# A two-layer trunk with mixture of experts: first unit in halves, small loads moved back, router on unnormed rows

## What was changed

The gain of the first norm comes as one row and is spread over the partitions by TensorE. Unit 0 is loaded, split and multiplied in two halves. Of the constants only the identity is loaded first; the lower bounds have a small load and turn of their own; masks, vectors, the rest of the constants and the taps are loaded behind units 3, 5, 8 and 10. TensorE's filler at the start is other and shorter. For the router, unnormed rows are turned, the gain is multiplied into the router, and the row's scale into the difference of the two logits; the experts' rows get their row scale in the split and the gain behind the gather. The gates are made in pass 0, and the empty combination of that pass is left out.

```diff
@@ SyncE
+            sp.dma_start(row[0:1, :], ev_norm_mix[0:1, :]).then_inc(gain_in, 16)
             for t in range(TT):
                 sp.dma_start(h[:, t, :], x[0, t * P:(t + 1) * P, :]).then_inc(x_in[t], 16)
-            sp.dma_start(cst[:, :], const_f32).then_inc(cst_in, 16)
-            for k in range(N_IN):
+            sp.dma_start(cst[:, 0:P], const_f32[:, 0:P]).then_inc(cst_in, 16)
+            for part in range(2):
+                at = slice(UNIT // 2 * part, UNIT // 2 * (part + 1))
+                sp.dma_start(raw[:, 0, at].rearrange("p (r n) -> p r n", r=4),
+                             cols(w_in, IN_COLS[0], 256)[:, 4 * part:4 * (part + 1), :]).then_inc(
+                                 landed[0] if part else first_half, 16)
+            sp.dma_start(low_rows, hgrn_lower_bounds).then_inc(low_in, 16)
+            for k in range(1, N_IN):
                 load(sp, k, cols(w_in, IN_COLS[k], 256))
-                if k == 0:
+                if k == 3:
+                    sp.dma_start(mask_rows, const_masks).then_inc(masks_in, 16)
+                if k == 5:
+                    sp.wait_ge(unit_done, 1)
...
-                if k == 2:
-                    sp.dma_start(mask_rows, const_masks).then_inc(masks_in, 16)
+                if k == 8:
                     sp.dma_start(gnorm_row[:, :], ev_gnorm[0:1, :].to_broadcast([P, P])).then_inc(gnorm_in, 16)
                     sp.dma_start(router[:, :, :], od_router[0].rearrange("(k p) e -> p k e", p=P)).then_inc(router_in, 16)
+                    sp.dma_start(cst[:, P:4 * P], const_f32[:, P:4 * P]).then_inc(cst_in, 16)
+                if k == 10:
                     sp.wait_ge(rows_zeroed, 1)
...
@@ GpSimd
-            load_row(ev_norm_mix[0:1, :])
@@ ScalarE, first unit
-            split_hi(act, 0)
+            for part, (arrived, split) in enumerate(((first_half, first_hi), (landed[0], hi_done))):
+                at = slice(UNIT // 2 * part, UNIT // 2 * (part + 1))
+                act.wait_ge(arrived, 16)
+                act.activation(hi_unit(0)[:, at], raw[:, 0, at], ACT.Copy).then_inc(split, 1)
@@ VectorE, first unit
-            split_lo(dve, 0)
-            turned_lo(0, 4)
+            for part, (ready, done) in enumerate(((first_hi, first_lo), (hi_done, lo_done))):
+                at = slice(UNIT // 2 * part, UNIT // 2 * (part + 1))
+                dve.wait_ge(ready, 1)
+                dve.tensor_tensor(lo_unit(0)[:, at], raw[:, 0, at], hi_unit(0)[:, at].bitcast(F32),
+                                  ALU.subtract).then_inc(done, 1)
+                for j in (2 * part, 2 * part + 1):
+                    turned_lo_bank(0, 4, j)
@@ TensorE, start
+            pe.wait_ge(blank, 2)
+            idle(1)
+            pe.wait_ge(gain_in, 16)
+            for half in range(2):
+                ins = pe.matmul(ps[:, half, :], one_row, row[0:1, 512 * half:512 * (half + 1)], start=True, stop=True)
+            ins.then_inc(gain_spread, 1)
+            idle(1)
             pe.wait_ge(cst_in, 16)
-            spin(4, 0)
             turn_stream(0, 4)
-            spin(8, 0)
+            pe.wait_ge(low_in, 16)
...
+            idle(3)
@@ ScalarE, router
-            squares(3)
...
+            for t in range(TT):
+                act.wait_ge(res_added, 8 + 2 * (t + 1))
+                act.activation(xs[:, t, :], h[:, t, :], ACT.Square, accum_out=ss[:, t:t + 1]).then_inc(sq_done, 1)
+                if t == 0:
+                    for half in range(2):
+                        act.wait_ge(turned, 12 + half + 1)
+                        act.activation(hT[:, 0, 4 * half:4 * (half + 1), :],
+                                       ps[:, half, :].rearrange("p (c n) -> p c n", c=4), ACT.Copy).then_inc(hT_first, 1)
+            for t in range(TT):
+                act.wait_ge(rstd_ready, 6 + t + 1)
+                act.activation(xs_hi[:, t, :], h[:, t, :], ACT.Copy, scale=rstd[:, t:t + 1]).then_inc(xs_split, 1)
@@ VectorE, router
-            norm_rows(3)
-            dve.memset(ps[:, 6:8, :], 0.0).then_inc(moe_ready, 1)
...
-            tick(DENSE - 1)
...
+            rest_of_rows(0)
+            dve.wait_ge(logits_done, 1)
...
+            rest_of_rows(1)
             dve.wait_ge(rank_done, 1)
...
             select(0)
...
+            tick(DENSE - 1)
             for r in range(4):
                 gather_lo(0, r, 0)
@@ TensorE, router
-            spin(9, 0)
-            turn_stream(3, 0)
...
-                ins = pe.matmul(ps[0:E, 4, 0:T], router[:, c, :], xTf[:, c, :], start=c == 0, stop=c == KD - 1)
-            ins.then_inc(logits_done, 1)
-            spin(1, 0)
-            pe.wait_ge(lgT_done, 1)
...
+            for t in range(TT):
+                for half in range(2):
+                    turn_rows(t, half)
+            pe.wait_ge(router_scaled, 1)
+            logits(0)
+            logits(1).then_inc(logits_done, 1)
             spin(3, 0)
             pe.wait_ge(mask_ready, 1)
...
+                            if not own_gather and p == 0 and k < 2 and ch % 2 == 0:
+                                pe.wait_ge(gath_lo, ch // 2 + 1)
...
-                    if k == 3:
+                    if k == 3 and (own_gather or p):
                         combine(p, 0)
```

More of the change, by code:

```diff
@@ L135, in build_program @@
         mhalf = sb("mhalf", [P, 8])
+        low_t = sb("low_t", [P, 4, 3])
         lowm = sb("lowm", [P, 4])
@@ L170, in build_program @@
         dec = [xs[:, 0, :], xs[:, 1, :]]
-        vec_rows = work[0:NV, 0:D]
+        vec_rows = work[0:NV, 5120:5120 + D]
+        low_rows = work[0:3, 4608:5120]
         mask_rows = work[:, 2048:3072]
@@ L191, in build_program @@
         zz = [work[:, 512 * i:512 * (i + 1)] for i in range(4)]
-        xTf = work[:, 0:2048].rearrange("p (c t) -> p c t", c=KD)
+        hT = work[:, 0:2048].rearrange("p (t c n) -> p t c n", t=TT, c=KD)
         moe_s = [work[:, 0:512], work[:, 512:1024]]
@@ L198, in build_program @@
         y_hi, y_lo = act_hi[:, FE - D:FE], act_lo[:, FE - D:FE]
+        blank_tile = selT[:, :].bitcast(F32)
+        one_row = work[0:1, 5636:5764]
         ps = ctx.enter_context(nc.psum_tensor("ps", [P, 8, 512], F32))
@@ L205, in build_program @@
         cst_in = sem("cst_in")
+        gain_in = sem("gain_in")
+        gain_spread = sem("gain_spread")
+        blank = sem("blank")
+        first_half = sem("first_half")
+        first_hi = sem("first_hi")
+        first_lo = sem("first_lo")
         vec_in = sem("vec_in")
@@ L615, in _ @@
                     act.wait_ge(unit_done, k + 1)
-                    act.activation(dec[0][:, 512 * k:512 * (k + 1)], ps[:, k, :], ACT.Sigmoid).then_inc(sig_done, 1)
+                    for m in range(2):
+                        ins = act.activation(dec[0][:, 512 * k + T * m:512 * k + T * (m + 1)],
+                                             ps[:, 2 * m if k == 0 else k, T * m:T * (m + 1)], ACT.Sigmoid)
+                    ins.then_inc(sig_done, 1)
                 if k == 2:
@@ L802, in expert_pass @@
                     c = k // 4
+                    if not own_gather and p == 0 and k == 1:
+                        act.wait_ge(gd_ready, 1)
+                        act.activation(ge[:, :], gd[:, :], ACT.Exp).then_inc(ge_done, 1)
                     if k < 4 * CHUNKS and k % 4 == 1:
@@ L866, in norm_rows, with turned_lo_bank @@
                         at = slice(512 * half, 512 * (half + 1))
-                        dve.scalar_tensor_tensor(xs[:, t, at], h[:, t, at], rstd[:, t:t + 1], row[:, at],
+                        gain = ps[:, half, :] if n == 0 else row[:, at]
+                        dve.scalar_tensor_tensor(xs[:, t, at], h[:, t, at], rstd[:, t:t + 1], gain,
                                                  ALU.mult, ALU.mult).then_inc(xs_ready if n < 4 else fin_ready, 1)
+            def turned_lo_bank(n, b0, j):
+                dve.wait_ge(xh_done, 4 * n + j + 1)
+                dve.tensor_tensor(xT_lo[:, 512 * j:512 * (j + 1)], ps[:, b0 + j, :],
+                                  xT_hi[:, 512 * j:512 * (j + 1)].bitcast(F32), ALU.subtract).then_inc(xl_done, 1)
             def turned_lo(n, b0):
                 for j in range(4):
-                    dve.wait_ge(xh_done, 4 * n + j + 1)
-                    dve.tensor_tensor(xT_lo[:, 512 * j:512 * (j + 1)], ps[:, b0 + j, :],
-                                      xT_hi[:, 512 * j:512 * (j + 1)].bitcast(F32), ALU.subtract).then_inc(xl_done, 1)
+                    turned_lo_bank(n, b0, j)
             def residual(n, banks, last):
@@ L883, in residual @@
                         ins.then_inc(res_added, 1)
+            dve.memset(blank_tile, 0.0).then_inc(blank, 1)
+            dve.memset(one_row, 1.0).then_inc(blank, 1)
             norm_rows(0)
-            split_lo(dve, 0)
-            turned_lo(0, 4)
-            split_lo(dve, 1)
[L889 to L894, removed]
+            for part, (ready, done) in enumerate(((first_hi, first_lo), (hi_done, lo_done))):
```

(120 more changed lines are left out.)

170 lines of the change are left out of this document (96 added, 74 removed).

## What the kernel has to compute

```python
def rmsnorm(x, g):
    return x * lax.rsqrt(jnp.mean(x * x, axis=-1, keepdims=True) + EPS) * g
# layer 0
h = h + even_mixer(rmsnorm(h, ev_norm_mix), w_in, conv_w, lb, gnorm_w, w_out)   # proj = rmsnorm(h) @ w_in first
h = h + swiglu(rmsnorm(h, ev_norm_ffn), w1, w3, w2)
# layer 1
h = h + conformer_conv(rmsnorm(h, od_norm_mix), ...)
h = h + moe_swiglu(rmsnorm(h, od_norm_ffn), w_router, moe_w1, moe_w3, moe_w2)
return rmsnorm(h, final_norm)

def moe_swiglu(hf, w_router, w1, w3, w2):
    logits = hf @ w_router
    top_val, top_idx = lax.top_k(logits, 2)
    gates = softmax(top_val)
    for e in range(8):
        out += dense_gate[:, e:e+1] * ((silu(hf @ w1[e]) * (hf @ w3[e])) @ w2[e])
```

## Where the time went without the edit

| | before |
|---|---|
| median of 3 runs | 1462.98 us (1461.3 to 1463.36) |
| the profiled execution | 1462.09 us, span 1460.3 us |
| TensorE matmul busy | 1425.7 us (98%) |
| VectorE busy | 1186.1 us (81%) |
| ScalarE busy | 939.0 us (64%) |
| chain that ended last | PE 90%, DVE 6%, SPq 2%, ACT 1% |
| DMA | 438.60 MB, mean 300 GB/s |

### Profiler output for the unedited kernel

The page is one execution under the profiler, slowest core; times in us unless marked ns, Lnnn a source line. Parts: engine busy times, 40 slices in busy tenths (PEclk is TensorE's granted clock), DMA queues, the critical chain, the costliest instruction groups (busy, mean ns, idle before and its releaser), DMA issues.

```text
span 1460.3 us, 18715 instructions
## 1 busy us (share of the span) xinstructions
PE 1425.7 (98%) x7644; PEld 1225.6 (84%) x7645; DVE 1186.1 (81%) x933; ACT 939.0 (64%) x727; POOL 143.8 (10%) x168
## 2 busy tenths in 40 slices
PE   7899999999999999999999999999999999999997
PEld 7898999988987788888888888888888888888885
DVE  3776655545986898899899899889989989988996
ACT  4534444434764777777777777677777767777774
POOL 0320454000960000000000000000000000000000
PEclk9999999999999999999999999999999999999999
DMA  7835677555355799999999999999999999999993
GB/s 222 270 131 160 209 240 256 175 200 176 128 188 187 265 366 355 386 357 369 340 352 362 380 371 361 357 350 361 361 379 368 363 339 367 361 358 381 348 373 140
DMA packets 206199, 438.60 MB, mean 300 GB/s; under 512 B 8560, under 2 KB 53744, under 8 KB 205344
## 3 DMA queue, kind: packets, MB, share of 16 engines
q1 hardware_dynamic: 203328, 427.95, 82.4%
q0 software_dynamic: 2784, 9.44, 1.8%
HBM read 430.02 MB, written 7.34 MB: 300 GB/s over the span
## 4 chain that ended last, share of the span: by engine, by line
PE 90%; DVE 6%; SPq 2%; ACT 1%; issue 1%; DMA 0%; POOL 0%; POOLq 0%; DVEq 0%; ACTq 0%
PE ps L1288 28%; PE ps L1290 28%; PE ps L1289 28%; DVE ps L1054 2%; PE ps L1633 2%; DVE w_lo L341 1%; PE ps L1362 1%; PE ps L1346 1%; PE ps L1562 1%; PE ps L1563 1%; SPq L363 1%; PE ps L1576 0%; PE ps L1577 0%; PE ps L1519 0%; SPq L416 0%
## 5 line engine op out<-in xcount | busy, mean ns | idle before, releaser
L341 DVE TENSOR_TENSOR w_lo<-raw,w_hi 128x2048 fp32r<-128x2048 f32 x398 | 918.9, 2311 | 175.1 <-ACT w_hi L336 172.7
L336 ACT ACTIVATE w_hi<-raw 128x2048 fp32r<-128x2048 f32 x398 | 761.9, 1917 | 253.6 <-PE ps L1290 236.3
L1288 PE MATMUL ps<-w_hi,xT_hi 128*128 128x512 f32 (+1 forms) x960 | 373.6, 389 | 1.4 <-DVE xT_lo L1172 1.4
L1290 PE MATMUL ps<-w_hi,xT_lo 128*128 128x512 f32 (+1 forms) x960 | 367.8, 383 | 0.0
L1289 PE MATMUL ps<-w_lo,xT_hi 128*128 128x512 f32 (+1 forms) x960 | 367.0, 382 | 0.0
L1288 PE MATMUL ps<-w_hi,act_hi 128*128 128x512 f32 x592 | 231.9, 392 | 1.2 <-DVE act_lo L1009 1.2
L1289 PE MATMUL ps<-w_lo,act_hi 128*128 128x512 f32 x592 | 230.5, 389 | 0.0
L1290 PE MATMUL ps<-w_hi,act_lo 128*128 128x512 f32 x592 | 230.5, 389 | 0.0
L1288 PEld LDWEIGHTS ps<-w_hi,xT_hi 128*128 128x128 f32 x960 | 180.5, 188 | 36.8 <-DVE w_lo L341 2.3
L1290 PEld LDWEIGHTS ps<-w_hi,xT_lo 128*128 128x128 f32 x960 | 180.5, 188 | 36.2
L1289 PEld LDWEIGHTS ps<-w_lo,xT_hi 128*128 128x128 f32 x960 | 180.8, 188 | 33.5
(11 more groups left out here) (221 smaller groups left out, 947.8 us busy)
## 6 DMA issues: line engine op xcount, KB each, us to landing
raw<-in_od_moe_w SPq DMA_DIRECT2D x336, 1024.0 KB, 7.1
raw<-in_ev_ffn_w SPq DMA_DIRECT2D x33, 1024.0 KB, 5.4
raw<-in_ev_w_in SPq DMA_DIRECT2D x14, 1024.0 KB, 9.9
raw<-in_od_w_pw SPq DMA_DIRECT2D x12, 1024.0 KB, 5.2
conv_mats<-mat_ring POOLq DMA_DIRECT2D x24, 256.0 KB, 5.3
raw<-conv_mats SPq DMA_DIRECT2D x6, 1024.0 KB, 4.8
raw<-in_ev_w_out SPq DMA_DIRECT2D x4, 1024.0 KB, 4.8
h<-in_x SPq DMA_DIRECT2D x2, 512.0 KB, 3.8
```

Source lines behind the costliest of these rows:

```text
L336: act.activation(hi_unit(k), raw[:, k % RAW, :], ACT.Copy).then_inc(hi_done, 2 if k == U_PW2 + 1 else 1)
L341: dve.tensor_tensor(lo_unit(k), raw[:, k % RAW, :], hi_unit(k).bitcast(F32), ALU.subtract).then_inc(lo_done, 2 if k == U_PW2 + 1 else 1)
L1288: pe.matmul(into, a_hi, b_hi, start=start, stop=False)
L1290: return pe.matmul(into, a_lo, b_hi, start=False, stop=stop)
```

## Timing with the edit

Run time went down by 1.2%.

| | before | after |
|---|---|---|
| median | 1462.34 us (4 runs) | 1444.63 us (4 runs, 1441.88 to 1445.52) |
| ratio, with its 95% interval | | 0.9876 (0.9859 to 0.9893) |
| profiled execution, span | 1462.09, 1460.3 us | 1444.28, 1442.5 us |

What follows compares the result with a forecast made beforehand. TensorE, busy for 98% of the span, was taken to bound the kernel. From 1463 us, 13 for the beginning and net 9 for routing and pass 0 were subtracted, giving 1441 us, range 1434 to 1451.

Steps and rivals of the forecast that it cites:

- The terms for the beginning: Start of the kernel: earlier first unit, fourth unit's wait and slow clock gone, about 1 us ahead of the second; 13 us.
- The term for the routing: Last residual add to first expert matmul: shorter path to the logits, earlier gathers, first unit waiting only for its channels; 8 us.
- that for pass 0: Pass 0: empty combination dropped, near 2 us won, against about 1 us for an exponential with its table load.
- The fourth unit's load was issued behind masks, vectors and taps, and then waited for the lower-bound chain: Beginning, ahead of the fourth unit: the 4.7 us wait and 2 us of slow clock should go.
- it counted about 1 us there: Beginning, ahead of the second unit: about 1 us should go.
- First unit 5 to 6 us earlier: Beginning: first weight matmul at 11 to 12, fed piece by piece by VectorE, so the unit ends 5 to 6 us earlier.
- the half clock in the gathers: First units and gathers: less filler keeps TensorE at half clock; with stalled pass 0 splits up to 1467 us; slower 0.05.

## Afterwards

### Why the prediction came out as it did

The forecast was faster, 1441 us in a range of 1434 to 1451; measured were 1444.63 against 1462.34 us. The terms for the beginning nearly came out as added up, but one place where the change pays was left out. The term for the routing was too large, and that for pass 0 had the wrong sign. All misses point the same way, so nothing came right by cancelling.

**Main cause.** The kernel is bound by TensorE, and most of the gain is at the beginning, where TensorE started on weights late and then waited for them. With the new beginning alone and the old routing the kernel took 1450.05 us, 12.7 less than the kernel before beside it and 5.4 more than the whole change. In the traces it is made up of a first unit that starts 4.4 us earlier, of waits of 1.16 and 4.74 us ahead of the second and the fourth unit, and of some 2 us of half clock, all of them gone. In the changed kernel more than half of it hangs on the placing of the vector rows: with them alone put back ahead of the second weight unit it took 1451.54 us, 6.9 us more. The second unit's load, issued at 8.65 instead of 4.03 us, then landed only at 19.7; TensorE idled for 4.62 us ahead of it and started it at half clock. Part of the later issue, 2.4 us, is a wait that came with putting the rows back. Before the change the same unit was as late (rounded from 20.87), but the first unit ran to 23.1, and only 1.16 us of idleness showed. With the first unit whole again instead of in halves the time was 1446.88 us; by the trace the halves are worth 2.3 us.

**"The fourth unit's load was issued behind masks, vectors and taps, and then waited for the lower-bound chain": right for the old kernel, but not the whole story.** Up to the last residual add ahead of the routing 12.2 us were won, where 13 were forecast. The old wait of 4.74 us had both delays in it, the late load and the chain, and in the changed kernel either one is hidden when the other is gone. With all small loads early again and the chain early, the fourth unit was rounded as late as before the change (33.77 and 33.87 us), but its remainder started 4.0 us sooner, and TensorE didn't wait for it. With the loads late and the chain back in its old place, the chain put 3.9 us between rounding and remainder, and the remainder was still ready 2.1 us before TensorE wanted it. With masks, router and taps back behind the third unit, and vector rows and chain in their new places, the kernel took 1444.40 us: these loads fill the slack of the fourth unit and cost nothing. Neither move was tried by itself on the kernel before. What the prediction left out is the second unit: it counted about 1 us there, as the old trace showed, and didn't ask what would wait first once the first unit came earlier. With both groups of small loads back the kernel took 1454.3 us, and the long wait, 5.45 us, stood there. What both groups cost beyond the 6.9 us of the vector rows, 2.7 us with overlapping intervals, isn't explained.

**First unit 5 to 6 us earlier.** Its first matmul came at 12.87 instead of 17.30, 4.4 us earlier. It wasn't fed piece by piece as forecast: it started later than the 11 to 12 estimated and then ran dense, 0.12 us a product. The shorter filler has a part in it, an estimated 1.3 us: before the change the first turned remainder was there near 16.0 us (its four pieces run from 15.27, 2.48 us in all), and TensorE's filler ran on until 17.30.

**Routing, 8 us: the term that was mis-sized.** From the last residual add to the first expert matmul 22.45 us became 16.28, so 6.2. The logits came as forecast (5.5 us behind the add, 5.2 estimated). The gathers, forecast to start 6 to 7 us earlier, started only 3.6 earlier, counted from the add: from the logits to the gathers 5.0 us had become 6.5. The granted clock there was 0.54 and 0.52 (0.96 before the change), and the filler ahead of the gathers, at 2.91 us, held them until 454.70, though the selection was ready at 452.99. Leaving out both fillers gave 1444.11 us, no difference that can be measured; but in the trace of that kernel the clock fell a microsecond sooner, and against traces with the fillers in which it fell as soon the way is 1.4 us shorter (16.45 against 17.89 us). The prediction did name the half clock in the gathers, but only as the way to a slower kernel.

**Pass 0, net 1 us won: wrong in sign.** From the first expert matmul to the end the trace went from 983.0 to 983.5 us. The exponential for the gates, priced at about 1 us, brings two table loads of 1.28 us on ScalarE, and TensorE waits 1.56 us ahead of the fifth expert unit. With a silu in its place, which leaves the gates unmade, both loads and the wait went, and the stretch took 981.9 us, 1.6 less. Even so only 1.1 us of the near 2 us of left-out products were won; the rest is not explained.

Sum: 12.2 + 6.2 - 0.5 = 17.9 us in the traces, 17.7 in the medians, where 22 were forecast.

### What to carry to other kernels

Before pricing a wait that a trace shows, move everything ahead of it and look for what waits next: a load that is late but hidden becomes the limit when its consumer comes earlier. Where two delays stand in a row, putting one back while the other stays mended shows nothing of its price: look at when the data was ready, not only at the wait. Put transfers of few rows behind units that have slack, and look at a unit's own way from issue to landing beside the DMA share, not only at the order of issue. Where the clock falls at another moment from run to run, compare traces in which it fell at the same one. A lone function from another table inside a tight stretch of ScalarE costs two table loads; make it where ScalarE waits anyway.

### What the runs showed of the hardware

- A 1 MB load took 9.1 us to land with no vector rows ahead of it, and 11.06 and 13.9 us behind a handful of loads of one to 31 rows, with a DMA share of 0.19 (52 GB/s) for 2 us shortly before the end in the former of these two; no run here shows what held it on the engines.
- TensorE was counted as fully busy from 443 to 448 us, with turns of 128 columns and products of 8 columns, and its granted clock was 0.54 in the stretch behind it; it was back at 1.00 from 455.3 on, behind six filler passes of 256 columns. Being busy in the profile was no sign here that the clock stays up.
- With the same routing code the clock fell behind the logits in one execution (5.5 us from the last residual add to the logits, 16.28 to the first expert matmul) and ahead of their end in another (6.6 and 17.89 us): 1.6 us that no edit made.
- A switch of ScalarE's functions showed as a table load of 1.28 us each way. The Trainium skill, "ScalarE: Activation LUTs", section "What ACT_TABLE_LOAD costs", gives about 1283 ns for the load itself; this trace agrees with its 1.28 us.
